# Five slots for weight chunks instead of three in the expert stage of a fused transformer kernel

## What was changed

Five slots take the weight chunks while the experts run: the three of the ring, one in the attention bias buffer `m.bias`, which the attention stages no longer need, and one in a tile of its own, `more`. Chunk c goes to slot c % 5. The two added slots have semaphores of their own. At the start of the stage SyncE issues the loads of chunks 3 and 4 before anything else; then chunk k + 5 is loaded when VectorE has finished chunk k. The path that is taken when an expert has more than 128 tokens keeps three slots.

```diff
+        self.own_landed = [signal(f"own_landed{i}") for i in range(OWN_RING - RING)]
...
+OWN_RING = 5
...
+    def refill(e, k):
+        sp.wait_ge(*m.weights_low.at(e * HALVES + 2 * (k + 1)))
+        s.load_chunk(sp, e, k + OWN_RING)
+
+    for c in range(RING, OWN_RING):
+        s.load_chunk(sp, 0, c)
     sp.dma_start(m.out_rows.ap()[0, 0:P, 0:TOK], m.c("zero")).then_inc(m.out_rows_stored.sem, 16)
     sp.wait_ge(*m.rows_scattered.at(64))
     sp.dma_start(s.rows[:, :], m.in_rows.ap()[1, 0:P, :]).then_inc(m.rows_landed.sem, 16)
     with sp.Fori(0, NE - 1) as e:
         for k in range(CHUNKS):
-            refill_expert(m, sp, e, k)
+            refill(e, k)
             if k == 3:
                 exchange(e)
-    for k in range(CHUNKS - RING):
-        refill_expert(m, sp, NE - 1, k)
+    for k in range(CHUNKS - OWN_RING):
+        refill(NE - 1, k)
...
+        self.more = sb("more", [P, SLOT], F32)
+
+    def slot(self, c):
+        j = c % OWN_RING
+        return self.m.slot(j) if j < RING else self.m.bias[:, 0:SLOT] if j == RING else self.more
+
+    def landing(self, c):
+        j = c % OWN_RING
+        if j < RING:
+            g = self.m.chunk + j
+            return self.m.landed[g % RING].sem, 16 * (g // RING + 1)
+        return self.m.own_landed[j - RING].sem, 16
+
+    def wait_chunk(self, act, e, c):
+        sem, first = self.landing(c)
+        act.wait_ge(sem, e * (16 * (CHUNKS // OWN_RING)) + (first + 16 * (c // OWN_RING)))
+
+    def load_chunk(self, sp, e, c):
+        src = expert_source(self.m, e, c // CHUNKS, c % CHUNKS)
+        sp.dma_start(self.slot(c)[:, 0:chunk_width(c % CHUNKS)], src.rearrange("a p w -> p (a w)"))\
+          .then_inc(self.landing(c)[0], 16)
...
-            m.wait_chunk(act, c, e * (CHUNKS // RING))
+            s.wait_chunk(act, e, c)
...
-                act.activation(s.w_high[:, c % BUFFERS, a * w:(a + 1) * w], m.slot(c)[:, a * w:(a + 1) * w], ACT.Copy)\
+                act.activation(s.w_high[:, c % BUFFERS, a * w:(a + 1) * w], s.slot(c)[:, a * w:(a + 1) * w], ACT.Copy)\
...
-                dve.tensor_tensor(s.w_low[:, c % BUFFERS, a * w:(a + 1) * w], m.slot(c)[:, a * w:(a + 1) * w],
+                dve.tensor_tensor(s.w_low[:, c % BUFFERS, a * w:(a + 1) * w], s.slot(c)[:, a * w:(a + 1) * w],
```

## What the kernel has to compute

```python
def moe_swiglu(x, w_router, b_router, w_gate, w_up, w_down):
    ...
    logits = (xt @ w_router).astype(jnp.float32) + b_router.astype(jnp.float32)
    top_logit, top_e = lax.top_k(logits, TOP_K)
    top_w = jax.nn.softmax(top_logit, axis=-1)
    ...
    def one_block(args):
        e, toks, w = args
        xb = xt[toks]
        h = jax.nn.silu(xb @ w_gate[e]) * (xb @ w_up[e])
        return (h @ w_down[e]) * w[:, None].astype(h.dtype)

    out = lax.map(one_block, (blk_expert, tok_buf.reshape(n_blk, RB), w_buf.reshape(n_blk, RB)))
    y = jnp.zeros((T, D), x.dtype).at[tok_buf].add(out.reshape(n_rows, D).astype(x.dtype))
    return y.reshape(B, S, D)
```

## Baseline

| What | Value |
|---|---|
| Median of 3 runs | 2333.66 us (2332.42 to 2336.24) |
| Profiled execution, own time | 2330.61 us |
| Span of the profile | 2328.8 us |
| TensorE (PE) busy | 2079.4 us, 89% |
| VectorE (DVE) busy | 1251.4 us, 54% |
| ScalarE (ACT) busy | 921.4 us, 40% |
| L1947, VectorE, w_low of the experts | 308.1 us busy, 86.1 us idle before it |
| L1895, ScalarE, w_high of the experts | 262.8 us busy, 113.9 us idle before it |
| Read from HBM, written | 377.66 MB, 17.17 MB |

### One profiled run, no edit

The page is one execution under the profiler, slowest core; times in us unless marked ns, Lnnn a source line. Parts: engine busy times, 40 slices in busy tenths (PEclk is TensorE's granted clock), DMA queues, the critical chain, the costliest instruction groups (busy, mean ns, idle before and its releaser), DMA issues. The chain is left out here.

```text
span 2328.8 us, 30049 instructions
## 1 busy us (share of the span) xinstructions
PE 2079.4 (89%) x11530; PEld 1665.7 (72%) x11530; DVE 1251.4 (54%) x1909; ACT 921.4 (40%) x1463; POOL 31.9 (1%) x50
## 2 busy tenths in 40 slices
PE   6899789899999999757999877899999889999995
PEld 2344357688888857527999764899999767777774
DVE  2235264555355334445775314566547577788875
ACT  2111057333133220304554113744433367677764
POOL 0300000000000000000000000000000000000000
PEclk8999899999999999878999888999999889999997
DMA  9882030223223274103554240045535388999995
GB/s 383 222 267 87 36 127 1 91 91 123 86 91 111 79 315 141 51 18 109 187 201 174 90 167 19 3 164 183 214 124 181 112 320 330 342 334 344 344 345 200
DMA packets 62295, 396.27 MB, mean 170 GB/s; under 512 B 7088, under 2 KB 15408, under 8 KB 20464
## 3 DMA queue, kind: packets, MB, share of 16 engines
q1 hardware_dynamic: 56336, 382.52, 45.5%
q0 software_dynamic: 3776, 10.24, 1.8%
q10 hardware_dynamic: 2080, 2.10, 0.3%
HBM read 377.66 MB, written 17.17 MB: 170 GB/s over the span
## 5 line engine op out<-in xcount | busy, mean ns | idle before, releaser
L1947 DVE TENSOR_TENSOR own_w_low<-ring,own_w_high 128x1024 fp32r<-128x1024 f32 (+1 forms) x240 | 308.1, 1327 | 86.1 <-ACT own_w_high L1895 85.8
L1895 ACT ACTIVATE own_w_high<-ring 128x1024 fp32r<-128x1024 f32 (+1 forms) x240 | 262.8, 1141 | 113.9 <-DMA ring<-in_up 55.7
L2361 PE MATMUL bank<-h_act,ring 128*128 128x256 f32 (+1 forms) x784 | 250.2, 478 | 12.2 <-PEq L2228 4.9
L2361 PEld LDWEIGHTS bank<-h_act,ring 128*128 128x128 f32 x784 | 154.1, 199 | 109.1 <-issue 93.3
L878 PE MATMUL bank<-h_high_ffn,w_high_ffn 128*128 128x256 f32 x704 | 201.4, 286 | 8.2 <-DVE h_low_ffn L438 4.1
L879 PE MATMUL bank<-h_low_ffn,w_high_ffn 128*128 128x256 f32 x704 | 201.1, 286 | 0.0
L880 PE MATMUL bank<-h_high_ffn,w_low_ffn 128*128 128x256 f32 x704 | 201.0, 285 | 0.0
L871 DVE TENSOR_TENSOR w_low_ffn<-ring,w_high_ffn 128x1024 fp32r<-128x1024 f32 (+1 forms) x120 | 159.0, 1327 | 74.2 <-ACT w_high_ffn L868 74.2
L868 ACT ACTIVATE w_high_ffn<-ring 128x1024 fp32r<-128x1024 f32 (+1 forms) x120 | 137.0, 1145 | 139.7 <-PE bank L880 139.7
L572 DVE RECIPROCAL scr<-scr 128x512 f32<-128x512 f32 (+2 forms) x31 | 81.7, 2635 | 170.0 <-ACT scr L550 170.0
L1809 PE MATMUL bank<-own_w_high,own_x_high 128*128 128x512 f32 (+1 forms) x384 | 149.6, 390 | 14.5 <-DVE own_w_low L1947 13.8
(11 more groups left out here) (356 smaller groups left out, 4239.6 us busy)
## 6 DMA issues: line engine op xcount, KB each, us to landing
ring<-in_up SPq DMA_DIRECT2D x132, 1024.0 KB, 5.1
ring<-in_down SPq DMA_DIRECT2D x48, 1408.0 KB, 7.0
work<-in_ada SPq DMA_DIRECT2D x26, 1024.0 KB, 15.0
ada_more<-in_ada SPq DMA_DIRECT2D x22, 1024.0 KB, 13.2
ring<-in_in_e SPq DMA_DIRECT2D x12, 1024.0 KB, 11.5
ring<-in_in_c SPq DMA_DIRECT2D x12, 1024.0 KB, 4.9
ring<-in_up0a SPq DMA_DIRECT2D x11, 1024.0 KB, 4.9
ring<-in_up0b SPq DMA_DIRECT2D x11, 1024.0 KB, 5.0
```

Of the source, the lines that this page charges most:

```text
L1895: act.activation(s.w_high[:, c % BUFFERS, a * w:(a + 1) * w], m.slot(c)[:, a * w:(a + 1) * w], ACT.Copy)\
L1947: dve.tensor_tensor(s.w_low[:, c % BUFFERS, a * w:(a + 1) * w], m.slot(c)[:, a * w:(a + 1) * w], s.w_high[:, c % BUFFERS, a * w:(a + 1) * ...
L2361: last = pe.matmul(bank[:, 0:tokens], w[:, j * P:(j + 1) * P], m.h[:, j, 0:tokens], start=(j == 0), stop=(j == KT - 1))
```

## A guess before measuring

The prediction took TensorE and the DMA queues to bound the expert stage after the change, both near 385 to 393 us. From 2333.7 us it took 33 off for the stage and added 3 for the start: 2304 us, range 2290 to 2320.

## Timing with the edit

Run time went down by 1.6%.

The kernel after takes 2296.91 us in the median (2296.17 to 2298.74, 4 runs), against 2333.64 us before. The ratio is 0.9838, with a 95% interval of 0.9825 to 0.9851: 36.7 us less. The span of the profiled execution is 2294.5 us, against 2328.8 us.

What follows compares the result with a forecast made beforehand.

Steps and rivals of the forecast that it cites:

- Neither TensorE nor the queues are full, because they wait for each other.: Expert stage before: TensorE idle 33.8 of 424.50 us, DMA share 0.90 at 336 GB/s; slots refill only after VectorE's split.
- At most two transfers in flight: Expert stage before: of three slots one is usually being split, so no more than two loads run at once.
- up to four: Expert stage after: the number of weight transfers the change was said to let be in flight at once.
- TensorE's own limit of about 390 us for the stage: Expert stage: 390.67 us busy, about 382 at full clock, plus about 1 us per expert waiting for turned tiles.
- The stage gets about 33 us shorter.: Expert stage: from 424.50 us, with TensorE's and the queues' limits both near 385 to 393 us.
- A limit of the queues near 375 GB/s: Expert stage: 140.5 MB takes 375 us, or 385 at 365 GB/s, plus some 8 us for the last chunk.
- The start, counted as 3 us, at most 5.3: Start of the expert stage: first rows queue behind 2 MB of weights, up to 5.3 us at 395 GB/s.
- The way to the slower side: Expert stage: 0.90 share is the real ceiling, transfers land later, start costs 5.3 us; 2339 us, chance of slower 0.03.

## Review

### Why the prediction was right, and where its sizes were off

The main cause is that three slots issue the weight loads too late. The load into a slot starts only when VectorE has split the chunk in it, so mostly one or two transfers were in flight (1.76 on average), and ScalarE, which splits the chunks first, waited 76.0 us for them in the 360 us in the middle of the stage. With five slots 2.26 are in flight on average, that wait is zero, and the expert stage takes 390.16 us in place of 432.68. With five slots and each load held back until the depth was three again, the kernel took 2336.04 us, ratio 0.9996 to the kernel before: the gain was gone.

- **Direction and time.** Forecast were 2304 us and a range of 2290 to 2320; measured were 2296.91 us, in the range. The forecast change was 30 us and the measured one 36.7. The difference is mainly that of two terms, which were off in opposite ways: the stage by 9.5 us, the start by 2.7 us.
- **"Neither TensorE nor the queues are full, because they wait for each other."** This held for the cause. With three slots and only half of each chunk loaded the kernel took 2297.9 us: the stage fell by 33.6 us to 399.1, most of it from fewer bytes to wait for. About 9 us of the 42.5 stayed. Of the 26.4 us that ScalarE still waited, 16.4 were for the chunk whose load is issued right behind the exchange of token rows. "At most two transfers in flight" was not quite so: while ScalarE waited, three were in flight for 4% of the time. And the "up to four" of the change are rare, 1% of the time; two or three are the rule.
- **TensorE's own limit of about 390 us for the stage.** Measured 390.16, but two errors cancelled in it. The busy time of 390.67 us came from a window that ended 8 us before the stage did; the whole stage has 398.81 us. It fell by 13.7 us, not by 9, mostly because the clock stopped falling after waits (26.8 us at the lower level before, 4.0 after). And 5.1 us of waits were left where 8 had been counted. That the sum still came to 390 is luck.
- **"The stage gets about 33 us shorter."** This is the term that was sized wrong: it was 42.5. The stage after was forecast well; the stage before had been read as 424.50 us and is 432.68 us long.
- **A limit of the queues near 375 GB/s, so 383 us for the stage with its end, 393 at 365 GB/s.** This step failed. It took two stretches at a busy share of 1.00 (395 and 365 GB/s) for the ceiling. In the kernel after, slices of 8.75 us reach 434 GB/s, the mean in the middle is 380 GB/s, and no wait on a weight load is left: TensorE sets the pace, and the queues do not. Where the queues end is not shown by any run. By the Trainium skill, DMA: Bandwidth & Descriptors (Measured), one transfer of 1 MB, issued from GpSimd, reaches 341 GB/s and one of 16 MB 425 GB/s on one core. These runs vary the number of transfers in flight and not the size of one, but agree in direction and in the upper figure: more bytes outstanding brought a higher rate, 341 and then 380 GB/s in the middle of the stage, with slices of 422 to 434.
- **The start, counted as 3 us, at most 5.3.** It cost 5.7 us, and by another way. The forecast had the first rows queue behind 2 MB of weights. The fetch of the rows took as long as ever (3.5 and 3.65 us). What took longer was the scatter of the rows that the fetch waits for (3.9 and 8.1 us): its last transfers now run at the same time as the weight loads. One load ahead of it cost nearly as much as two (7.8 and 8.1 us), so it is not simply a matter of the bytes ahead, and how the delay comes about stays open. Another 1.0 us went to issuing the two loads. With the two loads issued after the fetch the start was back to 14.5 us, and the kernel took 2292.78 us, ratio 0.9805 against 0.9838 for the change.
- **The way to the slower side, "deeper queues add no bandwidth", with 2339 us.** It did not come. Most transfers do land later (7.0 us in place of 5.6 for 1024 KB in the ring), but the rate went from 341 to 380 GB/s in the middle of the stage.

How deep is deep enough can be estimated from the rows. TensorE uses a chunk every 390.16 / 120 = 3.25 us, so with three slots a slot's round trip may take 9.8 us. With the median landing times of before and the time from ScalarE's start on a chunk to VectorE's end (3.5 us for a small one, 4.6 us for a large one, when nothing comes between), it takes 5.6 + 3.5 = 9.1 us for 11 of 15 chunks and 7.3 + 4.6 = 11.9 us for 4, a mean of 9.8 us. That leaves nothing for the exchange of rows or for the small operations that ScalarE and VectorE do in between. The mean alone is not enough, though: with three slots and half of each chunk loaded it would be 3.7 + 3.5 = 7.2 and 4.0 + 4.6 = 8.6 us, well under 9.8, and the stage was still 8.9 us longer than with five slots, while single loads, above all the one behind the exchange of rows, landed late (5.6 to 6.8 us). With a depth of four the limit is 13 us. Measured with a depth of four: 2300.99 us, ratio 0.9845, and a stage of 396.0 us, so the step from three to four brought 36.7 us of the 42.5 and the step to five the other 5.8. The ratio for depth five, 0.9838, is not clear of that for four; the 5.8 us are read from one trace of each.

What stays open: how much of what three slots lose is due to the exchange of rows, which no run moved, and how the weight loads delay the scatter.

### What to carry to other kernels

Compare the round trip of a slot (issue to landing, plus the passes that must end before it is free) with the number of slots times the time in which the last engine uses one chunk. Do it for the slowest load too, and not for the mean alone. Where the two are about equal the buffer is too shallow, even if the last engine and the queues look 90% busy; here one more in depth gave 36.7 of the 42.5 us that two gave. Early loads that fill new slots belong behind any small transfer that the first product waits for. When the time of a stage is to be forecast, take its window from its first product to the end of its last, or the base of the sum is wrong: here it was 8 us short.

### What was not expected of the hardware

- A busy share of 0.92 did not mean that the queues were within 8% of their rate. With more transfers in flight the share rose by 4 points and the rate by 11% (341 to 380 GB/s), with slices of 434 GB/s. So here the busy share of the DMA engines was no measure of the rate that was left.
- Two loads of 1 MB, issued by SyncE, doubled the wait for a scatter of rows issued by GpSimd (3.9 to 8.1 us). With one such load ahead of it the wait was nearly as long (7.8 us). Why one load costs as much as two is open.
- Halving every load took 1.9 of 5.6 us off the landing of a 1024 KB load, a third, but 3.3 of 7.3 us off that of a 1408 KB load. Fewer were in flight at once as well (1.25 on average in place of 1.76), so the two effects are not told apart.
